# Gate rows inside the shared expert's last step, one chunk's sums under its down product, and a second-layer load order

## The chip, the cores and the metric

The kernel runs on one core of a Trainium2 chip. Its engines are TensorE (PE, weight loads PEld), VectorE (DVE), ScalarE (ACT), GpSimd (POOL) and SyncE (SP), which here only issues transfers. The metric is the device time of one execution in microseconds, as the median of several runs.

## What the kernel computes

Two layers over 256 latent tokens and 256 context tokens of width 1024, all in float32. Each layer modulates and normalizes the tokens, attends in two ways, merges and projects, then runs a mixture of experts with one shared expert. The part that matters here, cut from the reference:

```python
mod = (silu_c @ ada_w[l] + ada_b[l])[:, None, :]      # six vectors of 1024, two streams (latent, context)
sh_a, sc_a, g_a, sh_f, sc_f, g_f = jnp.split(mod, N_MOD, axis=-1)
...
def grouped_moe(h, router_w, router_b, lp):
    ...                                               # two experts of 16 per token, weights `combine`
    out = (jax.nn.silu(h @ lp['sh_w_gate']) * (h @ lp['sh_w_up'])) @ lp['sh_w_down']
    for e in range(N_EXPERTS):
        he = jax.nn.silu(h @ lp['moe_w_gate'][e]) * (h @ lp['moe_w_up'][e])
        out = out + combine[:, e:e + 1] * (he @ lp['moe_w_down'][e])
    return out
x = x + g_f * y                                       # the last layer has the 256 latent tokens alone
```

## The kernel before

Every engine has its own hand-written list of instructions; semaphores order them. A helper `after(engine, event, key)` makes an engine wait for a named event, and everything behind it on that engine waits too. Line numbers here are those of the profile.

**Modulation.** The modulation matrix of a layer comes in twelve chunks (1024 rows by 512 columns, 2 MB), named by layer and number: (1,3) is the fourth of layer 1. `ada_work` on VectorE adds, for each of eight row blocks and each stream, a scaled block to a sum of 128 x 512 (lines 1755 and 1758; 16 sums for a chunk of two streams). When a chunk's sums are done, `ada_columns` on TensorE (line 604) adds them over the partitions, and `ada_bias` on VectorE (line 1725) adds the bias. The sums are spread over other work by the table `ADA_PLAN`: for each phase it names the chunks and how many sums go into each step. Chunks (1,2) and (1,3) use the same buffer, so the first sum of (1,3) waits for the column product of (1,2).

**Shared expert** (phase "sh"). Four steps f = 0 to 3. In each TensorE makes a gate product and an up product (line 891: 8 matmuls of 512 columns in layer 0, of 256 in layer 1; the trace shows a float32 matmul as two records); ScalarE makes a tanh (line 1486); VectorE makes two products (lines 2103 and 2107). The router's table of jobs is made meanwhile. Then come `gate_rows`: the vector g_f is turned into rows by a diagonal matrix on VectorE (`gate_diagonals`, line 1890: four blocks for each stream and half) and a product with ones on TensorE (line 615); ScalarE copies the result (line 1386). The diagonal buffer has room for one stream; the second stream's diagonals wait for TensorE. Last are the down products (line 908, two per tile of 128 tokens; four tiles in layer 0, two in layer 1). ScalarE copies them out (line 1494), VectorE multiplies by the gate rows and adds to the tokens (lines 2277 and 2278). In layer 0 the plan puts 12, 10 and 10 sums of chunks (1,2) and (1,3) into the steps f = 1 to 3; in layer 1 none.

On TensorE the order after the loop over f is: columns of step 2, `gate_rows`, columns of step 3, down products. On VectorE it is: sums of step 3, `gate_diagonals`, bias, then the four tiles.

**Routed experts.** Tokens are sorted by expert into main memory; a job is up to 128 sorted rows (layer 0) or 64 (layer 1) with one expert; layer 1 has 16 jobs in this run. A table in SBUF holds for each job the expert and the first row; it has 32 places, and those past the last job name expert 0. Job n uses buffers j = n mod 2: three weight slots (gate, up, down, 2 MB each) and one for the rows. In layer 1 (`experts_narrow`) ScalarE rounds each gate and up weight to a high part (lines 1576 and 1579, four pieces), VectorE makes the low parts of three pieces in place in the slot (line 2169) and GpSimd that of the fourth (line 2433). TensorE runs, for job n: up of job n, gate of job n+1 (lines 1024 and 1025, both named so), the turned hidden rows (lines 1050 and 1052), the turned rows of job n+2 (lines 1008 and 1010), and the down product (line 1063). The hidden rows come from VectorE (line 2212), after ScalarE has copied half of the up product (line 1623), which stands in ScalarE's list behind three pieces of the next up weight. A loop `Fori` runs two jobs per turn; the last turn stands alone.

SyncE issues the transfers in the order of its list, `experts(l)` for both layers. It waits for the job table, loads register values from it, waits for the two slots (last out projection weight, shared up weight), and issues gate, up and down of job 0 (line 1159), the rows of jobs 0 and 1 (line 1164), and gate, up, down of job 1. In the loop, for job n:

```python
gate_over(i, j)    # TensorE's gate of job n is over
load_w(ex, j, 0)   # gate of job n+2
up_over(i, j)      # TensorE's up of job n is over
load_w(ex, j, 1)   # up of job n+2
...                # rows of job n+4 (line 1218)
down_over(i, j)    # TensorE's down of job n is over
load_w(ex, j, 2)   # down of job n+2
...                # result rows of job n (line 1223)
```

Of the kernel before, what the change touches and what calls it, by code (L numbers as in the profile page):

```python
# [29 lines left out]
P = 128  # L30
# [7 lines left out]
DEPTH = 2  # L38
# [14 lines left out]
NE, EPG, NG = 16, 4, 4  # L53
FE = 512
KF = FE // P
# [112 lines left out]
def mod_streams(l, n):  # L168
# [9 lines left out]
            ("merge", 1): ([(1, n) for n in (6, 7, 8, 9)], [2] * 16),  # L178
            ("out", 0): ([(0, 11), (1, 0), (1, 1)], [8] * 6 + [0] * 2),
            ("out", 1): ([(1, 10), (1, 11)], [6, 6, 4, 0]),  # L180
            ("sh", 0): ([(1, 2), (1, 3)], [0, 12, 10, 10]),
            ("sh", 1): ([], [0] * 4)}


FIRST_PE = 3 * P
# [78 lines left out]
def build(nc, A, book):  # L264
    ctx = ExitStack()
    with ctx:
# [273 lines left out]
        def chunk_done(l, name, product_key):  # L540

            book["chunk_done", (l, name)] = ("pe_" + product_key[0], product_key)
# [16 lines left out]
        def _(pe):  # L559
# [322 lines left out]
            def shared(l):  # L882
                nt = nq_of(l)
                n = nt * P
                w = [chunk(pe, l, x).rearrange("p (k n) -> p k n", k=KD) for x in ("shg", "shu")]
                for f in range(KF):
                    for j in range(2):
                        key = ("sh", l, f, j)
                        ps = bank_open(pe, key)
                        for k in range(KD):  # L890
                            last = mm(ps[:, 0:n], w[j][:, k, f * P:(f + 1) * P], HT[:, k, 0:n], start=(k == 0), stop=(k == KD - 1))  # L891
                        product(last, key)
                        chunk_done(l, ("shg", "shu")[j], key)
                    if f == 0:
                        places(l)
                    if f == 1:
                        job_rows(l)
                ada_columns(l, "sh", KF - 2)
                gate_rows(l, 1)
                ada_columns(l, "sh", KF - 1)  # L900
                w = chunk(pe, l, "shd").rearrange("p (k n) -> p k n", k=KF)
                after(pe, "dve_sh", (l, KF - 1))
                for t in range(nt):
                    for h in range(2):
                        key = ("shd", l, t, h)
                        ps = bank_open(pe, key)
                        for k in range(KF):
                            last = mm(ps[:, :], HET[:, k, t * P:(t + 1) * P], w[:, k, 512 * h:512 * (h + 1)],
                                      start=(k == 0), stop=(k == KF - 1))
                        product(last, key)  # L910
                        chunk_done(l, "shd", key)

            def experts(l):

# [174 lines left out]
        def _(sp):  # L1089
# [53 lines left out]
            def experts(l):  # L1143
                e = lambda name: sem(f"{name}{l}")
                nq = nq_of(l)
                sp.wait_ge(e("tab_ready"), 1)

                before_last = sp.value_load(TAB[0:1, 65:66], min_val=1, max_val=TURNS - 1)

                def rows(j, n):  # L1150
                    r = sp.value_load(TAB[0:1, 32 + n:33 + n] if isinstance(n, int) else TAB[0:1, bass.ds(n + 32, 1)], min_val=0, max_val=SORTED)
                    return r

                def weights(j, n):
# [24 lines left out]
                load_rows(1, 1)  # L1179

                for x, s in enumerate((0, 1, 4)):
                    chunk_free(sp, *last_in_slot[l, s])
                    load_w(ex[1], 1, x)

                for j in range(2):
                    sp.nop().then_inc(e(f"y_stored{j}_"), 16)

                sp.nop().then_inc(e("e_y"), 2)
                for n in range(2):
                    sp.wait_ge(e("e_in_done"), n + 1)  # L1190
                    load_rows(n, n + 2)

                def gate_over(i, j):
                    sp.wait_ge(e("e_piece"), 24 * i + (12 * j + 4) if l == 0 else 16 * i + (8 * j + 4))

                def up_over(i, j):
                    sp.wait_ge(e("e_piece"), 24 * i + (12 * j + 8) if l == 0 else 16 * i + (8 * j + 8))

                def down_over(i, j):
                    if l == 0:  # L1200
                        sp.wait_ge(e("e_piece"), 24 * i + (12 * j + 16))
                    else:
                        sp.wait_ge(e("e_down"), 2 * i + (j + 1))

                def turn_of(i, more):
                    for j in range(2):

                        here = sp.snap(rows(j, 2 * i + j))
                        if more:
                            ex = sp.snap(weights(j, 2 * i + (2 + j)))  # L1210
                            r = sp.snap(rows(j, 2 * i + (4 + j)))
                            gate_over(i, j)
                            load_w(ex, j, 0)
                            up_over(i, j)
                            load_w(ex, j, 1)

                            sp.wait_ge(e("e_in_done"), 2 * i + (j + 3))
                            sp.dma_start(HE[j][0:ROWS[l], :], Hs[bass.ds(r, ROWS[l]), :]).then_inc(e(f"he_loaded{j}"), 16)
                            down_over(i, j)
                            load_w(ex, j, 2)  # L1220

                        sp.wait_ge(e("e_y"), 4 * i + (2 * j + 4))
                        sp.dma_start(Ys[bass.ds(here, ROWS[l]), :], YB[j][0:ROWS[l], :]).then_inc(e(f"y_stored{j}_"), 16)
                with sp.Fori(0, before_last) as i:
                    turn_of(i, True)
                turn_of(before_last, False)
                for j in range(2):
                    sp.wait_ge(e(f"he_loaded{j}"), 16 * before_last + 32)
                sp.wait_ge(e("y_stored1_"), 16 * before_last + 32)
                sp.nop().then_inc(e("experts_over"), 1)  # L1230

# [6 lines left out]
            for l in range(DEPTH):  # L1238
                for cl, name, s in layer_chunks(l):
                    if name == "back":  # L1240
                        x_back(l)
                        continue
                    load(cl, name)
                    if (cl, name) == (0, "ada0"):
                        row_loads()
                    if (cl, name) == (0, "ada2"):
                        token_loads()
                experts(l)
            for t in range(LTILES):
                after_layer(sp, DEPTH - 1, t)  # L1250
                sp.dma_start(A["out"][0, t * P:(t + 1) * P, :], X[:, t, :]).then_inc(sem("out_stored"), 16)
# [424 lines left out]
        def _(dve):  # L1676
# [561 lines left out]
            for l in range(DEPTH):  # L2238
# [25 lines left out]
                route_places(l)  # L2264
                shared(l, 1)
                route_table(l)
                for f in range(1, KF):
                    if f > 1:
                        shared(l, f)
                    ada_work(l, "sh", f)  # L2270
                gate_diagonals(l, 1)
                if l == 0:
                    ada_flush(*ADA_PLAN["sh", l][0][-1])
                after(dve, "act_gate", (l, 1, 1 if l < DEPTH - 1 else 0, 1))
                for t in range(nq_of(l)):
                    after(dve, "act_ys", (l, t, 1))
                    link(tt(YS[:, t, :], YS[:, t, :], GATE[:, t // LTILES, :], ALU.mult))
                    sig(tt(X[:, t, :], X[:, t, :], YS[:, t, :], ALU.add), "dve_ysx", (l, t))
                    after(dve, "dve_ysx", (l, t))
                (experts if l == 0 else experts_narrow)(l)  # L2280
                combine(l)

# [208 lines left out]
```

## Time and profile before

| | us |
|---|---|
| median of 3 runs (1738.67 to 1757.6) | 1747.0 |
| the profiled execution | 1747.64 |
| its span, first to last instruction | 1745.4 |
| TensorE busy in it | 1554.3 (89%) |
| VectorE busy | 1055.5 (60%) |
| ScalarE busy | 742.4 (43%) |
| GpSimd busy | 508.0 (29%) |

Times in the rows are microseconds from the start of the span. Busy shares are averages over stages with different limits; the stages of the change are the shared expert of layer 0 (581 to 695), that of layer 1 (1379 to 1428) and the routed experts of layer 1 (1429 to 1727).

### The profile page before, as it was taken

What the parts mean: (1) busy time and instruction counts of PE and PEld (TensorE: products, weight loads), DVE (VectorE), ACT (ScalarE), POOL (GpSimd) and SP (SyncE); (2) the same over time, 40 slices, a digit from 0 to 9 for tenths busy, and PEclk for the clock granted to TensorE, in tenths of its full rate; (3) what the DMA queues carried; (4) which work ended last, traced back from release to release, by engine and by line L of the source; (5) the groups of instructions that cost most, each with busy time, mean ns of one, the idle gap of its engine ahead of it and who ended that gap; (6) DMA issues with size and microseconds to landing.
All of it is one profiled execution on the core that took longest, in us unless ns stands there. A gap on an engine that the chain in (4) does not pass through costs nothing.

```text
span 1745.4 us, 19822 instructions
## 1 busy us (share of the span) xinstructions
PE 1554.3 (89%) x6674; PEld 1072.7 (61%) x6674; DVE 1055.5 (60%) x1723; ACT 742.4 (43%) x1155; POOL 508.0 (29%) x453
## 2 busy tenths in 40 slices
PE   7999898799999978999999749979889988999994
PEld 2776566566745633888888547646786754555551
DVE  5575478545466353988888466427555536566662
ACT  2432255411101102888888454225320125667661
POOL 1665600001001100444444357640010103334340
PEclk9999999899999798999999879989899989999997
DMA  9331400213273225799999383230256367999992
GB/s 388 161 121 36 162 32 1 97 48 145 76 310 126 94 107 222 279 399 408 401 407 410 121 325 116 90 145 1 97 193 271 138 258 288 368 410 401 407 368 84
DMA packets 36627, 371.50 MB, mean 213 GB/s; under 512 B 4304, under 2 KB 4432, under 8 KB 16720
## 3 DMA queue, kind: packets, MB, share of 16 engines
q1 hardware_dynamic: 32672, 356.47, 51.6%
q0 software_dynamic: 3600, 13.11, 2.0%
q8 instruction: 40, 0.66, 0.1%
q10 hardware_dynamic: 288, 1.05, 0.1%
q14 instruction: 27, 0.22, 0.0%
HBM read 349.11 MB, written 21.50 MB: 212 GB/s over the span
## 4 chain that ended last, share of the span: by engine, by line
PE 61%; DMA 10%; DVE 9%; POOL 6%; issue 5%; ACT 5%; SPq 2%; ACTq 0%; POOLq 0%; DVEq 0%
PE PS L954 5%; DMA W<-in_moe_w_gate 5%; PE PS L956 5%; PE PS L955 5%; PE PS L829 5%; PE PS L891 5%; PE PS L815 4%; PE PS L666 2%; PE PS L803 2%; PE PS L805 2%; PE PS L804 2%; PE PS L668 2%; PE PS L667 2%; PE PS L650 2%; ACT HT_R L1576 2%
## 5 line engine op out<-in xcount | busy, mean ns | idle before, releaser
L956 PE MATMUL PS<-VS_R,HT_R 128*128 128x512 f32 x384 | 151.2, 394 | 0.0
L1504 ACT ACTIVATE VS_R<-W 128x1024 fp32r<-128x1024 f32 x128 | 132.7, 1064 | 29.2 <-PE PS L956 25.5
L2406 POOL TENSOR_TENSOR W_R<-W,VS_R 128x1024 fp32r<-128x1024 f32 x32 | 81.3, 2541 | 196.0 <-ACT VS_R L1504 196.0
L2121 DVE TENSOR_TENSOR W_R<-W,VS_R 128x1024 fp32r<-128x1024 f32 x96 | 121.0, 1302 | 15.4 <-ACT VS_R L1504 14.5
L954 PE MATMUL PS<-VS_R,OT_R 128*128 128x512 f32 x256 | 101.9, 398 | 0.0
L1025 PE MATMUL PS<-W_R,OT_R 128*128 128x512 f32 x256 | 101.2, 395 | 0.0
L955 PE MATMUL PS<-W_R,OT_R 128*128 128x512 f32 x256 | 100.2, 391 | 0.0
L803 PE MATMUL PS<-X_R,KTD_R 128*128 128x512 f32 (+1 forms) x256 | 92.3, 360 | 4.0 <-issue 3.9
L1973 DVE TENSOR_TENSOR W_R<-W,KTD_R 128x1024 fp32r<-128x1024 f32 x32 | 38.9, 1224 | 85.5 <-ACT KTD_R L1456 85.5
L1408 ACT ACTIVATE STG<-PS,MB 128x512 f32<-128x512 f32 (+1 forms) x96 | 59.2, 617 | 72.1 <-DVE MB L1904 58.0
L2387 POOL TENSOR_TENSOR QT<-STG 128x512 f32<-128x512 f32 (+1 forms) x16 | 23.2, 1451 | 228.4 <-DVE STG L1988 228.4
L2433 POOL TENSOR_TENSOR W_R<-W,HT_R 128x1024 fp32r<-128x1024 f32 x16 | 45.4, 2836 | 149.1 <-ACT HT_R L1576 149.1
L667 PE MATMUL PS<-W_R,X_R 128*128 128x512 f32 x224 | 88.4, 395 | 0.0
L804 PE MATMUL PS<-HT_R,KTD_R 128*128 128x512 f32 (+1 forms) x256 | 87.3, 341 | 0.0
L805 PE MATMUL PS<-X_R,W_R 128*128 128x512 f32 (+1 forms) x256 | 87.2, 341 | 0.0
L891 PE MATMUL PS<-HT,W 128*128 128x512 f32 (+1 forms) x256 | 86.8, 499 | 0.0
L815 PE MATMUL PS<-OT,W 128*128 128x512 f32 (+1 forms) x256 | 85.7, 487 | 0.0
L2169 DVE TENSOR_TENSOR W_R<-W,HT_R 128x1024 fp32r<-128x1024 f32 x48 | 56.0, 1221 | 48.6 <-ACT HT_R L1576 48.6
L2169 DVE TENSOR_TENSOR W_R<-W,VS_R 128x1024 fp32r<-128x1024 f32 x48 | 64.1, 1364 | 33.2 <-ACT VS_R L1579 33.2
L1576 ACT ACTIVATE HT_R<-W 128x1024 fp32r<-128x1024 f32 x64 | 62.5, 1046 | 49.8 <-DMA W<-in_moe_w_gate 47.1
L1463 ACT ACTIVATE STG<-PS 128x512 f32<-128x512 f32 (+1 forms) x32 | 15.7, 490 | 158.2 <-PE PS L805 158.2
L956 PEld LDWEIGHTS PS<-VS_R,HT_R 128*128 128x128 f32 x384 | 73.1, 190 | 15.9
(307 smaller groups left out, 3873.5 us busy)
## 6 DMA issues: line engine op xcount, KB each, us to landing
W<-in_moe_w_gate SPq DMA_DIRECT2D x32, 2048.0 KB, 10.0
W<-in_moe_w_up SPq DMA_DIRECT2D x32, 2048.0 KB, 14.6
QT<-in_moe_w_down SPq DMA_DIRECT2D x16, 2048.0 KB, 9.3
KTM<-in_moe_w_down SPq DMA_DIRECT2D x16, 2048.0 KB, 9.6
W<-in_ada_w SPq DMA_DIRECT2D x12, 2048.0 KB, 13.4
W<-in_w_g SPq DMA_DIRECT2D x8, 2048.0 KB, 8.0
VS<-in_ada_w SPq DMA_DIRECT2D x6, 2048.0 KB, 7.7
KTM<-in_ada_w SPq DMA_DIRECT2D x5, 2048.0 KB, 12.0
```

The source lines that it names most:

```text
L667: mm(ps[:, :], XHI[:, k, xs], wl[:, k, :], start=False, stop=False)
L803: mm(ps[:, 0:n], GHI[j][:, k, :], XHI[:, k, 0:n], start=(k == 0), stop=False)
L804: mm(ps[:, 0:n], GHI[j][:, k, :], XLO[:, k, 0:n], start=False, stop=False)
L805: last = mm(ps[:, 0:n], wl[:, k, :], XHI[:, k, 0:n], start=False, stop=(k == KD - 1))
L815: last = mm(ps[:, 0:n], w[:, k, b * P:(b + 1) * P], OT[:, j, k, 0:n], start=(k == 0), stop=(k == 3))
L891: last = mm(ps[:, 0:n], w[j][:, k, f * P:(f + 1) * P], HT[:, k, 0:n], start=(k == 0), stop=(k == KD - 1))
L954: mm(ps[:, :], xh[:, xs], wh[:, ws], start=first, stop=False)
L955: mm(ps[:, :], xh[:, xs], wl[:, ws], start=False, stop=False)
L956: last = mm(ps[:, :], xl[:, xs], wh[:, ws], start=False, stop=final)
L1504: fn(HIGH[p], ESLOT[3 * j + x][:, 1024 * p:1024 * (p + 1)], ACT.Copy).then_inc(e("e_high"), 1)
L2121: tt(ELOW[3 * j + x][:, cols], ESLOT[3 * j + x][:, cols], HIGH[p], ALU.subtract).then_inc(e("e_low"), 1)
L2169: tt(ELOW[3 * j + x][:, cols], ESLOT[3 * j + x][:, cols], high[p], ALU.subtract).then_inc(e("e_low"), 1)
```

## The change

On TensorE `gate_rows` moves from behind the loop over f to between the gate and the up product of the last step. On VectorE the diagonals move up, ahead of the sums of step 2 and the shared products of step 3. The table gives 8 and 8 sums to the steps f = 1 and 2 (chunk (1,2)), none to f = 3, and 6, 6, 4 to new steps under the first three tiles of the down products (chunk (1,3)), with its column product behind the third tile. In layer 1 SyncE runs a list of its own, `experts_narrow`: gate and down of job 0 are issued when the first slot is free, up of job 0 when the shared up weight is used; and the loop asks for the gate weight of the other buffer, one job further on, before the rows and the down weight. The last turn of the loop thereby asks for one gate weight past the last job. Register values are loaded at the head of each job, four instead of three.

```diff
-            ("sh", 0): ([(1, 2), (1, 3)], [0, 12, 10, 10]),
-            ("sh", 1): ([], [0] * 4)}
+            ("sh", 0): ([(1, 2), (1, 3)], [0, 8, 8, 0, 6, 6, 4, 0]),
+            ("sh", 1): ([], [0] * 8)}
...
                         chunk_done(l, ("shg", "shu")[j], key)
+                        if (f, j) == (KF - 1, 0):
+                            gate_rows(l, 1)
...
                 ada_columns(l, "sh", KF - 2)
-                gate_rows(l, 1)
-                ada_columns(l, "sh", KF - 1)
                 w = chunk(pe, l, "shd").rearrange("p (k n) -> p k n", k=KF)
...
                         chunk_done(l, "shd", key)
+                    ada_columns(l, "sh", KF + t)
...
+            def experts_narrow(l):
...
+                after(sp, "pe_hT", ("hT", l, 1, streams(nq * P)[-1][0], 3))
+                ex = [expert(0), expert(1)]
+                chunk_free(sp, *last_in_slot[l, 2])
+                load_w(ex[0], 0, 0)
+                load_w(ex[0], 0, 2)
+                chunk_free(sp, *last_in_slot[l, 3])
+                load_w(ex[0], 0, 1)
+                sp.wait_ge(e("sorted_stored"), 2 * 16 * nq)
+                for j in range(2):
+                    load_rows(first_row(j), j)
+                for x, s in enumerate((0, 1, 4)):
+                    chunk_free(sp, *last_in_slot[l, s])
+                    load_w(ex[1], 1, x)
...
+                following = expert(2)
+                sp.wait_ge(e("e_piece"), 4)
+                load_w(following, 0, 0)
+
+                def turn_of(i, more):
+                    for j in range(2):
+
+                        here = first_row(2 * i + j)
+                        if more:
+                            ex = expert(2 * i + (2 + j))
+                            following = expert(2 * i + (3 + j))
+                            r = first_row(2 * i + (4 + j))
+                            sp.wait_ge(e("e_piece"), 16 * i + (8 * j + 8))
+                            load_w(ex, j, 1)
+                            sp.wait_ge(e("e_piece"), 16 * i + (8 * j + 12))
+                            load_w(following, 1 - j, 0)
+                            sp.wait_ge(e("e_in_done"), 2 * i + (j + 3))
+                            load_rows(r, j)
+                            sp.wait_ge(e("e_down"), 2 * i + (j + 1))
+                            load_w(ex, j, 2)
...
+                sp.wait_ge(e("ew_loaded0_"), 16 * before_last + 32)
...
-                experts(l)
+                (experts if l == 0 else experts_narrow)(l)
...
-                for f in range(1, KF):
-                    if f > 1:
-                        shared(l, f)
-                    ada_work(l, "sh", f)
+                ada_work(l, "sh", 1)
+                shared(l, 2)
                 gate_diagonals(l, 1)
-                if l == 0:
-                    ada_flush(*ADA_PLAN["sh", l][0][-1])
-                after(dve, "act_gate", (l, 1, 1 if l < DEPTH - 1 else 0, 1))
+                ada_work(l, "sh", 2)
+                shared(l, 3)
                 for t in range(nq_of(l)):
+                    ada_work(l, "sh", KF + t)
+                    after(dve, "act_gate", (l, 1, 1 if l < DEPTH - 1 else 0, 1))
                     after(dve, "act_ys", (l, t, 1))
...
+                if l == 0:
+                    ada_flush(*ADA_PLAN["sh", l][0][-1])
```

In layer 0 SyncE's list issues and waits as before; only helper functions of it are written out.

## Rows read from the trace of the kernel before

**Rows 1.** Timeline of PE, layer 0's shared expert: start, us, operation, idle before and releaser.
```profile
615.16 27.73 PE L891 MATMUL PS<-HT,W 128*128 128x512 f32 x64
...
656.99 6.00 PE L615 MATMUL PS<-STG,CST 128*128 128x512 f32 x8 [12.42 <-DVE STG L1890]
662.83 1.84 PE L604 MATMUL PS<-CST,RT 128*128 128x1 f32 x16
664.53 27.71 PE L908 MATMUL PS<-KTM,KTD 128*128 128x512 f32 x64
```

**Rows 2.** Timeline of DVE, same stretch.
```profile
616.52 6.70 DVE L1758 SCALAR_TENSOR_TENSOR RT<-W,CS,RT 128x512 f32<-128x512 f32 x10
...
644.68 0.88 DVE L1755 TENSOR_SCALAR RT<-W,CS 128x512 f32<-128x512 f32 x2 [12.07 <-PE PS L604]
...
648.84 0.69 DVE L2107 SCALAR_TENSOR_TENSOR KTD<-STG,PS 128x512 f32<-128x512 f32 x1
...
656.07 1.65 DVE L1890 TENSOR_SCALAR STG<-CST,MODS 128x128 f32<-128x128 f32 x8
...
694.24 1.23 DVE L2278 TENSOR_TENSOR X<-X,VS 128x1024 f32<-128x1024 f32 x1
```

**Rows 3.** Timeline of SP's queue, layer 0: first weight of the experts.
```profile
644.25 0.36 SPq L1159 DMA_DIRECT2D W<-in_moe_w_gate  x1
```

**Rows 4.** Timeline of DVE, layer 1: the job table is done.
```profile
1394.67 0.18 DVE L2095 CAST TAB<-PS 1x32 int32<-1x32 f32 x1
```

**Rows 5.** Chain of waits, layer 1: rows of job 0 from issue to landing.
```profile
1411.86 20.34 DMA OT<-sorted_h
```

**Rows 6.** Timeline of ACT, start of layer 1's experts.
```profile
1428.77 2.00 ACT L1576 ACTIVATE HT_R<-W 128x1024 fp32r<-128x1024 f32 x2 [2.62 <-DVE X L2278]
1433.69 0.60 ACT L1582 ACTIVATE OT_R<-PS 128x512 fp32r<-128x512 f32 x1 [2.92 <-PE PS L1010]
```

**Rows 7.** Timeline of SP's queue, layer 1's experts.
```profile
1409.80 0.35 SPq L1159 DMA_DIRECT2D W<-in_moe_w_gate  x1
...
1468.75 0.34 SPq L1159 DMA_DIRECT2D QT<-in_moe_w_down  x1
...
1505.82 0.34 SPq L1159 DMA_DIRECT2D QT<-in_moe_w_down  x1
...
1622.14 0.34 SPq L1159 DMA_DIRECT2D KTM<-in_moe_w_down  x1
1624.96 0.52 SPq L1223 DMA_DIRECT2D sorted_y<-STG  x1
1628.25 0.35 SPq L1159 DMA_DIRECT2D W<-in_moe_w_gate  x1
```

**Rows 8.** Stretches: length, busy us of PE, PEld, DVE, ACT, POOL; PE clock, DMA share, GB/s.
```profile
1428.80:1468.70 39.90, 28.96 (x93) 16.38 (x93) 29.73 (x24) 23.85 (x29) 13.83 (x5) 0.79 0.76 282
...
1484.50:1505.80 21.30, 19.16 (x61) 10.05 (x61) 13.24 (x14) 13.65 (x18) 8.19 (x3) 0.84 0.94 359
1505.80:1521.60 15.80, 15.80 (x61) 9.12 (x62) 8.47 (x10) 10.39 (x14) 5.17 (x2) 1.00 0.95 382
...
1571.70:1689.80 118.10, 112.05 (x421) 63.63 (x422) 75.73 (x79) 79.53 (x106) 46.99 (x14) 1.00 1.01 405
```

**Rows 9.** Timeline of PE, turned hidden rows of jobs 2 and 9.
```profile
1494.12 0.33 PE L1050 MATMUL PS<-CST,STG 128*128 128x128 f32 x1 [2.14 <-DVE STG L2212]
```
```profile
1630.44 0.33 PE L1050 MATMUL PS<-CST,STG 128*128 128x128 f32 x1 [0.83 <-DVE STG L2212]
```

**Rows 10.** DMA view: GB/s in 40 slices of 1606 to 1646; landing medians of 1571.7 to 1689.8.
```profile
GB/s 381 275 262 393 393 459 442 320 516 393 475 426 393 459 442 393 442 360 356 184 410 459 410 426 352 483 442 410 459 442 393 442 459 410 328 320 270 393 410 410
```
```profile
W<-in_moe_w_up SPq DMA_DIRECT2D x7, 2048.0 KB, 13.8
...
OT<-sorted_h SPq DMA_DIRECT2D x7, 256.0 KB, 11.2
```

**Rows 11.** Page, DMA issues: loads of 2 MB mostly alone in the queue.
```profile
W<-in_w_g SPq DMA_DIRECT2D x8, 2048.0 KB, 8.0
```

More of the change, by code:

```diff
@@ L1191, in experts @@
                     load_rows(n, n + 2)
[L1193 to L1199, printed above, removed]
-                    if l == 0:
-                        sp.wait_ge(e("e_piece"), 24 * i + (12 * j + 16))
-                    else:
-                        sp.wait_ge(e("e_down"), 2 * i + (j + 1))
                 def turn_of(i, more):
@@ L1211, in turn_of @@
                             r = sp.snap(rows(j, 2 * i + (4 + j)))
-                            gate_over(i, j)
+                            sp.wait_ge(e("e_piece"), 24 * i + (12 * j + 4))
                             load_w(ex, j, 0)
-                            up_over(i, j)
+                            sp.wait_ge(e("e_piece"), 24 * i + (12 * j + 8))
                             load_w(ex, j, 1)
@@ L1218, in turn_of @@
                             sp.dma_start(HE[j][0:ROWS[l], :], Hs[bass.ds(r, ROWS[l]), :]).then_inc(e(f"he_loaded{j}"), 16)
-                            down_over(i, j)
+                            sp.wait_ge(e("e_piece"), 24 * i + (12 * j + 16))
                             load_w(ex, j, 2)
@@ L1228, in experts, with expert, first_row, load_w @@
                     sp.wait_ge(e(f"he_loaded{j}"), 16 * before_last + 32)
+                sp.wait_ge(e("y_stored1_"), 16 * before_last + 32)
+                sp.nop().then_inc(e("experts_over"), 1)
+            def experts_narrow(l):
+                e = lambda name: sem(f"{name}{l}")
+                nq = nq_of(l)
+                sp.wait_ge(e("tab_ready"), 1)
+                before_last = sp.value_load(TAB[0:1, 65:66], min_val=1, max_val=TURNS - 1)
+                def expert(n):
+                    at = TAB[0:1, n:n + 1] if isinstance(n, int) else TAB[0:1, bass.ds(n, 1)]
+                    return sp.snap(sp.value_load(at, min_val=0, max_val=NE - 1) + NE * l)
+                def first_row(n):
+                    at = TAB[0:1, 32 + n:33 + n] if isinstance(n, int) else TAB[0:1, bass.ds(n + 32, 1)]
+                    return sp.snap(sp.value_load(at, min_val=0, max_val=SORTED))
+                def load_w(ex, j, x):
+                    sp.dma_start(ESLOT[3 * j + x], expert_w[x][bass.ds(ex, 1)].rearrange("o p n -> p (o n)")).then_inc(
+                        e(f"ew_loaded{3 * j + x}_"), 16)
+                def load_rows(r, j):
+                    sp.dma_start(HE[j][0:ROWS[l], :], Hs[bass.ds(r, ROWS[l]), :]).then_inc(e(f"he_loaded{j}"), 16)
+                after(sp, "pe_hT", ("hT", l, 1, streams(nq * P)[-1][0], 3))
[12 more added lines that the diff above has]
+                for j in range(2):
+                    sp.nop().then_inc(e(f"y_stored{j}_"), 16)
+                sp.nop().then_inc(e("e_y"), 2)
+                for j in range(2):
+                    r = first_row(j + 2)
+                    sp.wait_ge(e("e_in_done"), j + 1)
+                    load_rows(r, j)
[3 more added lines that the diff above has]
+                def turn_of(i, more):
+                    for j in range(2):
+                        here = first_row(2 * i + j)
[8 more added lines that the diff above has]
+                            sp.wait_ge(e("e_in_done"), 2 * i + (j + 3))
+                            load_rows(r, j)
+                            sp.wait_ge(e("e_down"), 2 * i + (j + 1))
+                            load_w(ex, j, 2)
+                        sp.wait_ge(e("e_y"), 4 * i + (2 * j + 4))
+                        sp.dma_start(Ys[bass.ds(here, ROWS[l]), :], YB[j][0:ROWS[l], :]).then_inc(e(f"y_stored{j}_"), 16)
+                with sp.Fori(0, before_last) as i:
+                    turn_of(i, True)
+                turn_of(before_last, False)
+                for j in range(2):
+                    sp.wait_ge(e(f"he_loaded{j}"), 16 * before_last + 32)
+                sp.wait_ge(e("ew_loaded0_"), 16 * before_last + 32)
@@ L2266, in _ @@
                 route_table(l)
-                for f in range(1, KF):
-                    if f > 1:
-                        shared(l, f)
-                    ada_work(l, "sh", f)
+                ada_work(l, "sh", 1)
+                shared(l, 2)
                 gate_diagonals(l, 1)
-                if l == 0:
-                    ada_flush(*ADA_PLAN["sh", l][0][-1])
-                after(dve, "act_gate", (l, 1, 1 if l < DEPTH - 1 else 0, 1))
+                ada_work(l, "sh", 2)
+                shared(l, 3)
                 for t in range(nq_of(l)):
+                    ada_work(l, "sh", KF + t)
+                    after(dve, "act_gate", (l, 1, 1 if l < DEPTH - 1 else 0, 1))
                     after(dve, "act_ys", (l, t, 1))
```

## The prediction

> **What bounds the kernel now.** The change touches two places: the shared expert of each layer, and the routed experts of layer 1. I read the chain of waits first (who works there), then each engine's timeline in those stretches, then the stretch table and the DMA view for the expert loop.
>
> Shared expert, layer 0. TensorE ends the gate and up products at 642.9 and starts the down products only at 664.5 [rows 1]; the 21.7 us between are VectorE's. It begins the sums of chunk (1,3) at 644.7, after 12 us of idling for the column product of chunk (1,2), does six, its own two shared products and the other ten, and makes the gate diagonals only at 656.1 [rows 2]; TensorE's gate rows wait for those, 12.4 us idle [rows 1]. The layer's experts begin after VectorE's last addition, at 695.5 [rows 2].
>
> Experts, layer 1. There are 16 jobs. Call step n what TensorE does between two down products: up of job n, gate of job n+1, hidden turned, down of job n. The down weights of job n+2 are asked for when step n's down is over, so those issues mark the ends: step 0 ends at 1468.7, step 2 at 1505.8, step 9 at 1622.1 [rows 7]. The loop has two bounds close to each other. From 1505.8 to 1521.6 TensorE is busy all of 15.8 us at granted clock 1.00: its floor for a step. From 1571.7 (step 6's end) to 1689.8 (step 13's) the seven steps take 118.1 us, 16.87 each, and the DMA share is 1.01 at 405 GB/s [rows 8]: there the transfers bind, 16.87 x 405 = 6.83 MB, three weights of 2.1 MB plus two of 0.26. In that stretch TensorE waits 0.83 us a step, for VectorE's hidden product [rows 9]. Step 2, 1484.5 to 1505.8, takes 21.3 at clock 0.84: a wait of 2.14 us, then a down product at the lower level [rows 8, 9].
>
> **Part 1: gate rows inside the last shared step, chunk (1,3) under the down products (layer 0).** Nothing is added or dropped; 32 sums go from 12, 10, 10 to 8, 8, then 6, 6, 4 under the down products. One product, 16 of the trace's matmul records, is 27.73/4 = 6.93 us [rows 1]; a sum is 0.67, eight diagonals 1.65, a shared step's second VectorE product 0.69 [rows 2]. New course, in the old times up to 615: gate product of the last step ends at 615.2 + 3 x 6.93 = 636.0. VectorE does 8 sums (to 621), its products of step 2 (to 630, behind TensorE's up product at 629), the first 8 diagonals (to 631.6): ready 4 us before TensorE asks. It then stands until TensorE's first gate rows free the diagonal buffer. The four gate-row products took 6.0 us with two such waits in them [rows 1]; without any they would be 4 x 2 x 0.43 = 3.5 (0.43 = 6.93/16, a record of 512 columns). I take 3.8, as one of the two handshakes overlaps. The last up product ends at 636.0 + 3.8 + 6.93 = 646.7. VectorE meanwhile: second diagonals to 638.8, 8 sums to 644.2, its first product to 644.9, the second after TensorE, 647.5. TensorE's column product of chunk (1,2), 1.8 us [rows 1], goes to 648.5, and the down products start there: 16.0 us earlier than 664.5. Inside them comes chunk (1,3)'s column product, 1.8, ahead of the last tile. Net 14.2.
>
> Cover: the 16 sums left (10.7 us) and the per-tile work lie in VectorE's idle time between tiles of 6.9 us; by the same count it ends the last sum at about 668, TensorE asks at 669. A miss of that cover costs up to 3 us. On SyncE's queue the first expert's loads wait for the up product: 644.3 [rows 3] becomes 648.2; the experts start at 681, so 33 us lie between. The second expert's gate load waits behind the last sum, 668.5; behind it in the queue stands the up load, and the third load still waits for the down products, as before. All are asked for before the experts start. VectorE's bias adds follow its last addition, 0.3 us, off ScalarE's path. **Layer 0: 14.2 us (bounds 11 to 16).**
>
> **Part 2: layer 1, the start.** The same move makes the down products begin 0.8 us earlier, for the diagonals no longer stand between. SyncE had register values at 1394.9 [rows 4] but sent the first weight at 1409.8 [rows 7], after the up product. Now gate and down weights leave at about 1397 and are in by 1408 (4.2 MB at 405 GB/s, 10.4 us), and only the up weight waits. So the rows of job 0, which landed at 1432.2 behind 6.3 MB [rows 5], have one weight ahead and land near 1420. ScalarE starts at 1428.8 - 0.8 = 1428.0 and no longer loses the 2.92 us it waited for those rows [rows 6]. Together 3.7: step 0 ends at 1465.0. Its own 40 us (clock 0.79 [rows 8]) are conversions on ScalarE and VectorE, which don't change.
>
> **Part 3: layer 1, the loop.** Per job SyncE now asks for up(n+2) after up(n), for the gate of job n+3 after gate n+1, then rows, down, store. The gate load thus has one more step of lead. It costs a fourth register load before the first issue: the store's issue and three took from 1624.96 to 1628.25 [rows 7], so about +0.9 us; the up load goes out some 7 us into a step, where it went at 6.6, but ahead of the gate instead of behind it.
>
> Step 2 was late because the gate of job 3 waited behind down of job 2: it goes out near 1450 now, and step 2 runs at the floor: 21.3 - 15.8 = 5.5 more. Steps 3 and on: at the floor while loads have lead. The up weights of job 3 should land 13.5 us after step 0's end (down 2 with an idle queue about 8 us, as such loads took [rows 11], with the store 8.6, then one weight at 2.1/0.43 = 4.9), and step 2's hidden product needs them at 15.8 + 2.5 (now they land about 3.3 into a step and the wait is 0.83 [rows 7, 9, 10]). Lead 4.8 us. A step at the floor uses 15.8 of the 16.87 that its transfers take, so the lead is gone after 4.8/1.07, some 5 steps; step 6 ends at 1465.0 + 6 x 15.8 = 1559.8, before at 1571.7. From there the transfers bind as now, 16.87 a step, and nothing more is won. **Layer 1: 11.9 us (bounds 8, if step 2 is cured by four fifths and no lead is left after it, and 20, the floor to the end).**
>
> The rate falls once per step, as the job's rows land (issue plus 11.2 us): to 262, 184 and 270 GB/s at the lowest in three steps, near 425 else [rows 10]; each dip loses about 0.75 us, and no order of the loads takes it away. I keep 16.87. The Trainium skill (SBUF — State Buffer, Door 1: The DMA port swizzle) has a rule for such a dip: a transfer to 64 partitions reaches 8 of the 16 ports, 218 GB/s instead of 436. By that rule an estimate for a step's transfers is 3 x 4.8 + 1.2 + 0.6 = 16.2 us, the lead would last to the end, and the time would be that of rival 2; the trace agrees in where the dip lies, not in the total.
>
> The 17th gate load, of no job, goes ahead of the last job's down weights: 4.9 us that lie in a cover of about 11 (that weight is used late in the step after next); if the cover is gone it costs 4.9.
>
> **Sum.** The profiled execution took 1747.64 (span 1745.4, 2.2 around it), next to the median of 1747.0. 1747.6 - 14.2 - 11.9 = 1721.5, on the median 1721.
>
> **Rivals.**
> 1. *Order counts for nothing: the transfers bind from the start.* For: share 1.01, same bytes plus 2.1 MB. Against: 0.94 to 0.95 until 1521.6, and step 0 with 0.76 [rows 8]. Then the loop gives only the earlier start, 3.7: 1747.6 - 14.2 - 3.7 = 1730.
> 2. *TensorE's floor to the end.* A deeper queue runs the transfers at the 425 seen between dips: 6.83/0.425 = 16.1. Steps then take about 15.8 to 16.1; step 13 ends at 1465.0 + 13 x 15.9 = 1672 instead of 1689.8. 1747.6 - 14.2 - 18 = 1715; at the full floor 1713. For: the rate between dips. Against: 16.87 in each of seven steps with no idle DMA [rows 8]. The estimate by the Trainium skill's port rule above comes out here too.
> 3. *VectorE's handshakes eat part 1.* If diagonals and sums come 3.5 us late in both places, part 1 gives 7: 1728.
> 4. *Slower: the granted clock falls in every step.* Place: TensorE's wait for the hidden product. At 0.83 us the clock stays 1.00; at 2.14, step 2, the step took 4.5 us more than today's 16.87 [rows 8, 9]. If the later first issue and the extra gate wait make each up land 1.3 us later, all steps 1 to 13 go that way: 13 x 4.5 - 18 = +40, 1787; with part 1 and the earlier start won, it decides from 4 such steps (17.9/4.5). Against: up is now ahead of gate, 4.9 us earlier in the queue.
>
> **How the numbers follow.** Forecast 0.60, rivals 0.16, 0.14, 0.06, 0.04. The forecast alone spans 1714 to 1729 (bounds of the parts). The runs before lie between 1738.7 and 1757.6, so about 1% (1729.5) is what can be told from no change. Rivals 1 and 3 lie at that line, half of them counted as no change, and noise puts a little of the forecast there: faster 0.77, same 0.19, slower 0.04. The range 1708 to 1734 takes in rivals 1 to 3 with some run noise.
>
> **What would show it.** In layer 0: gate rows between the last two shared products with under 1 us of waiting; first down product about 2 us after the last up product; TensorE's column product of (1,3) before the last tile without a wait. In layer 1: two weights out near 1397 minus 14; rows in before ScalarE's first piece; step 2 near 15.8 at clock 1.00; the gate weights landing a whole step before use; steps near 16.9 with share 1.0 from the sixth or seventh on. Wrong if the steps are not at the floor early (rival 1), stay there late (rival 2), or the first down product comes over 5 us after the last up.

## The result, and the profile after

The changed kernel takes 1737.6 us (median of 9 runs, 1728.7 to 1741.6), the kernel before 1749.9 (9 runs): ratio 0.9927, 95% interval 0.9901 to 0.9954. That is 0.7% faster where 1.5% was forecast; 1737.6 lies above the range of 1708 to 1734, and inside the 1% called no change. The profiled execution took 1733.0 us, its span 1730.8 at granted clock 0.949, against 1747.6 and 1745.4.

Layer 0's shared expert first: TensorE's timeline, which answers to [rows 1].

```profile
607.96 20.87 PE L891 MATMUL PS<-HT,W 128*128 128x512 f32 x48
628.66 3.97 PE L615 MATMUL PS<-STG,CST 128*128 128x512 f32 x8
632.47 7.03 PE L891 MATMUL PS<-HT,W 128*128 128x512 f32 x16
639.34 1.84 PE L604 MATMUL PS<-CST,RT 128*128 128x1 f32 x16
641.04 20.85 PE L908 MATMUL PS<-KTM,KTD 128*128 128x512 f32 x48
661.72 1.84 PE L604 MATMUL PS<-CST,RT 128*128 128x1 f32 x16
663.42 7.11 PE L908 MATMUL PS<-KTM,KTD 128*128 128x512 f32 x16
```

VectorE's timeline there, which answers to [rows 2].

```profile
629.72 1.73 DVE L1956 TENSOR_SCALAR STG<-CST,MODS 128x128 f32<-128x128 f32 x8 [5.39 <-PE PS L615]
...
658.21 2.74 DVE L1824 SCALAR_TENSOR_TENSOR RT<-W,CS,RT 128x512 f32<-128x512 f32 x4
...
672.53 1.23 DVE L2343 TENSOR_TENSOR X<-X,VS 128x1024 f32<-128x1024 f32 x1
```

The gate rows (L615) stand between two shared products, take 3.97 us and wait for nothing; the down products (L908) begin 1.5 us after the last up product. From the start of the products of step 2 to the end of the last addition it is 65.8 us, before 80.3: 14.5 less. This execution was 7.2 us ahead of before already when that stretch began (607.96 against 615.16); that is not the change's, and the ratio above averages over such differences.

SyncE's queue in layer 1's experts answers to [rows 7] (L1237 are the weights, L1241 token rows, L1288 the store).

```profile
1379.04 0.35 SPq L1237 DMA_DIRECT2D W<-in_moe_w_gate  x1
1379.48 0.38 SPq L1237 DMA_DIRECT2D QT<-in_moe_w_down  x1
1391.87 0.33 SPq L1237 DMA_DIRECT2D W<-in_moe_w_up  x1
...
1447.08 0.34 SPq L1237 DMA_DIRECT2D QT<-in_moe_w_down  x1
...
1510.20 0.34 SPq L1237 DMA_DIRECT2D QT<-in_moe_w_down  x1
...
1598.35 0.34 SPq L1237 DMA_DIRECT2D KTM<-in_moe_w_down  x1
...
1672.25 0.34 SPq L1237 DMA_DIRECT2D KTM<-in_moe_w_down  x1
```

The down loads mark the ends of steps 0, 4, 9 and 13. Gate and down weights leave 12.4 us ahead of the up weights, as foreseen. ScalarE's start answers to [rows 6]: its first rows piece no longer waits.

```profile
1409.70 2.00 ACT L1642 ACTIVATE HT_R<-W 128x1024 fp32r<-128x1024 f32 x2 [2.62 <-DVE X L2343]
1411.61 0.58 ACT L1648 ACTIVATE OT_R<-PS 128x512 fp32r<-128x512 f32 x1
```

The stretch table answers to [rows 8] (same columns): steps 1 to 4, steps 5 to 13, and steps 10 and 11 by themselves.

```profile
1447.10:1510.20 63.10, 63.10 (x241) 36.32 (x241) 41.46 (x44) 45.78 (x60) 25.83 (x8) 1.00 0.99 383
1510.20:1672.30 162.10, 148.94 (x541) 83.12 (x542) 94.91 (x99) 102.14 (x135) 61.21 (x19) 0.97 1.01 388
1598.40:1618.10 19.70, 17.57 (x61) 9.38 (x61) 10.55 (x11) 11.33 (x15) 7.70 (x3) 0.91 1.01 385
1618.10:1634.90 16.80, 16.02 (x61) 9.11 (x62) 10.57 (x11) 11.34 (x15) 5.88 (x2) 1.00 1.01 381
```

Steps 1 to 4 run at TensorE's floor: 63.1 us, all busy. Then 9 steps take 162.1 us, 18.0 each, with the DMA share at 1.01 and 388 GB/s where before had 405. Counted from the landing of the last scatter of layer 1's sorted rows (1397.2 before, 1378.8 after), the gain is 3.3 us at the end of step 0, 8.9 at step 2, 9.4 at step 4, and -0.8 at step 13: the loop gives back all that it won, and the last store comes 3.2 us later than before. The DMA view of two of these steps shows where the rate goes; it answers to [rows 10].

```profile
GB/s 492 360 459 442 360 455 270 266 287 283 262 455 311 463 455 369 500 410 410 492 393 426 442 336 250 270 274 426 328 258 422 447 414 467 414 430 442 377 475 459
...
W<-in_moe_w_up SPq DMA_DIRECT2D x2, 2048.0 KB, 17.2
W<-in_moe_w_gate SPq DMA_DIRECT2D x2, 2048.0 KB, 21.6
...
OT<-sorted_h SPq DMA_DIRECT2D x2, 256.0 KB, 19.8
```

Between the dips the rate is what it was. But where before had two or three slices of 1 us in a dip, the first dip here has five at 262 to 287 GB/s, and the second seven at 250 to 336 with one of 426 among them. The loads land 17 to 22 us after their issue, before 11 to 14: the queue is deeper. TensorE's waits for the hidden product have grown too, from 0.83 us [rows 9] to

```profile
1644.77 0.33 PE L1051 MATMUL PS<-CST,STG 128*128 128x128 f32 x1 [2.40 <-DVE STG L2278]
```

in step 12, whose down product then runs 8.78 us in place of 7.1.

### The profile page after: what moved, and what is told of

It reads as the page before. It is cut to its first block, busy times and chain, and to the rows that moved or that the text cites. A ratio compares the mean times of both kernels' runs of the same rounds, so it can differ in the third digit from the quotient of the medians.

```text
span 1730.8 us, 19875 instructions
## 1 busy us (share of the span) xinstructions
PE 1546.8 (89%) x6674; PEld 1069.9 (62%) x6674; DVE 1052.8 (61%) x1723; ACT 742.0 (43%) x1155; POOL 509.2 (29%) x453
## 4 chain that ended last, share of the span: by engine, by line
PE 66%; DVE 10%; DMA 7%; POOL 7%; issue 5%; ACT 3%; SPq 1%; ACTq 0%; POOLq 0%; DVEq 0%
PE PS L955 5%; PE PS L957 5%; PE PS L956 5%; PE PS L829 5%; PE PS L891 5%; DMA W<-in_moe_w_up 5%; PE PS L815 4%; PE PS L1064 4%; PE PS L666 3%; PE PS L803 2%; PE PS L804 2%; PE PS L805 2%; PE PS L908 2%; PE PS L668 2%; PE PS L667 2%
## 5 line engine op out<-in xcount | busy, mean ns | idle before, releaser
L2473 POOL TENSOR_TENSOR W_R<-W,VS_R 128x1024 fp32r<-128x1024 f32 x32 | 81.0, 2532 | 181.6 <-ACT VS_R L1570 181.6
L2187 DVE TENSOR_TENSOR W_R<-W,VS_R 128x1024 fp32r<-128x1024 f32 x96 | 120.7, 1299 | 15.5 <-ACT VS_R L1570 14.5
L2500 POOL TENSOR_TENSOR W_R<-W,VS_R 128x1024 fp32r<-128x1024 f32 x16 | 59.9, 3745 | 106.3 <-ACT VS_R L1645 106.3
L1425 ACT ACTIVATE STG<-PS 128x512 f32<-128x512 f32 (+2 forms) x56 | 30.6, 546 | 122.4 <-PE PS L668 82.6
L2402 POOL TENSOR_TENSOR RR<-RR,HALF 128x8 f32<-128x8 f32 (+3 forms) x56 | 75.2, 1343 | 4.7
## 6 DMA issues: line engine op xcount, KB each, us to landing
W<-in_moe_w_up SPq DMA_DIRECT2D x32, 2048.0 KB, 16.1
```

The source lines that it names most:

```text
L2187: tt(ELOW[3 * j + x][:, cols], ESLOT[3 * j + x][:, cols], HIGH[p], ALU.subtract).then_inc(e("e_low"), 1)
```

## The experiments

My theory after the result: a job's 64 token rows go into 64 partitions; such a load runs at about half rate, and with many loads open the 16 DMA engines have run apart when it comes (some are still at earlier loads while others are at the rows), so that its slow stretch grows. The rivals: the execution was an odd one; the gate load straight ahead of the rows does it; or the clock falls do it. Every time per step below is over steps 5 to 13, as the 18.0 above, and every ratio is to runs of the kernel before from the same round.

**Each part alone.** Part 1 alone keeps SyncE's old list:

```
-                (experts if l == 0 else experts_narrow)(l)
+                experts_old(l)
```

> Part 1 alone: layer 0's shared expert as after the change, SP's loads of layer 1 in the order of before. Theory (part 1 is worth what the two traces show, 80.31 - 65.80 = 14.5 us, and the whole of the change's shortfall lies in layer 1's new order): about 14 us less than before, ratio 0.992, and steps of layer 1 at 16.87 us from the fifth down-weight load to the fourteenth, as in before. Rival (the steps of 18.0 us after the change came from that execution, or from part 1 starting layer 1 earlier, not from the order): the steps are 17.5 us or longer here too.

Measured: 1740.8 us against 1748.2, ratio 0.9957 (0.9939 to 0.9975).

The order alone is the kernel before with the new list for layer 1:

> The new order of layer 1's loads alone, layer 0's shared expert as before. Theory (the deeper queue of the new order stretches each step to about 18.0 us once the lead is used up): the first down-weight load leaves about 3.4 us earlier after the routing table, the third about 9 us, and 9 steps of some 1.1 us too much take it back: within 3 us of before, ratio 0.998 to 1.002. Rival (the prediction's step: the transfers bind at 16.87 us a step, as before): 12 us less, ratio 0.993.

Measured: 1746.9, ratio 0.9989 (0.9964 to 1.0014). The stretch table, steps 5 to 13, of the order alone and of part 1 alone:

```profile
1525.90:1686.60 160.70, 151.84 (x541) 84.09 (x542) 94.27 (x99) 102.47 (x135) 60.80 (x19) 0.95 1.01 385
```
```profile
1524.20:1676.40 152.20, 145.46 (x541) 82.14 (x542) 97.18 (x100) 102.63 (x136) 61.26 (x18) 0.99 1.00 400
```

The order alone has 17.9 us a step, part 1 alone 16.9: the order makes the long steps, and no gain of it by itself is seen. Part 1's median gain, 7.4 us, is less than the 14 expected, so it ran a second time:

> Part 1 alone a second time, for another trace. Theory (the median of part 1 alone, 7.4 us below before where its trace showed 13.5 us, comes from executions in which some of the first steps of layer 1 run at a lowered clock): the scatter of layer 1's rows lands 12 to 15 us earlier than before again, and the time from there to the last store is 326 to 335 us. Rival (part 1 itself is worth 7 us in most executions): the scatter lands only some 7 us earlier.

Measured: 1736.4 against 1750.8, ratio 0.9924 (0.9894 to 0.9953). The scatter lands at 1384.9 (1383.7 the first time, 1397.2 before), and the last store is issued 325.1 us after it, where 326 to 335 were expected. Over all traces of this study it lands at 1384.1 on average in the ten with part 1 and at 1396.4 in the three without: 12.3 us. The first trace is of an execution of 1733.9 us in a spread of 1732.9 to 1745.8, so what the longer ones lose was not seen; the two medians put part 1 between 7 and 14 us.

**Rows over 128 partitions.** In the changed kernel, and in the kernel before:

```
-  sp.dma_start(HE[j][0:ROWS[l], :], Hs[bass.ds(r, ROWS[l]), :])
+  sp.dma_start(HE[j], Hs[bass.ds(r, P), :])
...
```

> The changed kernel with layer 1's loads of token rows made 128 rows into 128 partitions (512 KB) in place of 64 rows into 64 (256 KB); the additional 64 rows are not used, so the result is the same and more bytes move. Theory (the stretch at 250 to 290 GB/s in each step is the 64-partition rows load, whose packets run at half rate and, with the queue 15 to 22 us deep, meet weight packets of engines that lag): the stretch goes, and in spite of 256 KB more per step the steps fall from 18.0 to 16.0 to 16.6 us, some 12 to 18 us less than the changed kernel. Rival (the place of the rows load behind the next gate load, or a loss in the memory for many open transfers, whatever the partitions): steps stay at 18 us or grow by the 0.6 us that 256 KB take at 405 GB/s.

> The kernel before with layer 1's loads of token rows made 128 rows into 128 partitions; the additional 64 rows are not used. Theory (half-rate packets of 64-partition loads): the dip of 2.2 us in each step goes, worth about 1.1 us, against 0.6 us for the additional bytes, so steps go from 16.87 to 16.1 to 16.6 us and the kernel gains 3 to 8 us. Rival: steps grow by 0.6 us to 17.5, and the kernel loses some 8 us.

Measured: in the changed kernel 1720.1 us, ratio to before 0.9839 (0.9815 to 0.9863); in the kernel before 1765.9, ratio 1.0095 (1.0073 to 1.0117). The changed kernel so edited, steps 5 to 13, and the rate in 40 slices of 1598 to 1638:

```profile
1514.30:1661.70 147.40, 143.56 (x542) 81.71 (x541) 94.75 (x99) 103.08 (x135) 60.95 (x19) 1.00 1.01 427
```
```profile
GB/s 459 410 418 352 434 483 426 426 459 365 438 426 410 475 410 426 459 410 442 385 373 487 426 426 459 348 471 426 459 442 393 410 475 410 426 459 320 467 442 410
```

More bytes, fewer microseconds: 16.4 a step at 427 GB/s, and no stretch below 300. The kernel before so edited, where I had expected 16.1 to 16.6 and the rival says 17.5, has 18.4 us a step, in pairs:

```profile
1596.00:1617.70 21.70, 19.10 (x61) 10.12 (x61) 14.93 (x13) 12.89 (x17) 8.03 (x3) 0.84 0.89 375
1617.70:1633.50 15.80, 15.80 (x61) 9.12 (x62) 8.24 (x10) 10.16 (x14) 3.83 (x1) 1.00 0.95 382
```
```profile
PE PS L1050 <- DVE STG L2212: 10.5, 4, 2.7
```

The second fence is the view of TensorE's waits (total, times, longest). DMA share 0.89: the transfers no longer bind. In every second step TensorE waits up to 2.7 us for VectorE's hidden product, the clock falls, and the step takes 21.7, as step 2 did before [rows 8, 9]. So in the old order wide rows lose: VectorE's work falls unevenly on the steps, 14.9 us in one and 8.2 in the next. Why it settles into pairs I have not tried.

**The same bytes in two 64-partition transfers.**

```
   sp.dma_start(HE[j][0:ROWS[l], :], Hs[bass.ds(r, ROWS[l]), :])
+  sp.dma_start(HE[j][64:P, :], Hs[bass.ds(r, ROWS[l]), :])
...
```

> The changed kernel with each 64-row load issued twice, into partitions 0 to 63 and into partitions 64 to 127, so that a step moves the same 512 KB for rows as the 128-row version, in two transfers of 64 partitions. The second copy is not used. Theory (the partitions that one transfer spans decide): the slow stretches stay, twice as many bytes in them, and steps are 18 to 20 us. Rival (the extra bytes, their place in the queue or another by-effect made the 128-row version quick): 16.4 to 16.6 us a step.

Measured: 1760.0 us, ratio 1.0045 (1.002 to 1.0069).

```profile
1519.40:1702.60 183.20, 158.15 (x542) 85.64 (x542) 94.43 (x99) 101.97 (x135) 60.94 (x18) 0.92 0.99 361
```

20.4 us a step, a little over the 18 to 20 expected, with the bytes of the kernel that took 16.4: what counts is the partitions that one transfer spans.

**How deep the queue is, and what stands ahead of the rows.** The following gate load moves behind the down load (the diff, gate last); or it only changes places with the rows load (rows first):

```
   load_w(ex, j, 1)
-  sp.wait_ge(e("e_piece"), 16 * i + (8 * j + 12))
-  load_w(following, 1 - j, 0)
   sp.wait_ge(e("e_in_done"), 2 * i + (j + 3))
   load_rows(r, j)
   sp.wait_ge(e("e_down"), 2 * i + (j + 1))
   load_w(ex, j, 2)
+  sp.wait_ge(e("e_piece"), 16 * i + (8 * j + 12))
+  load_w(following, 1 - j, 0)
```

> The changed kernel with the load of the following gate weights issued behind the down weights in place of ahead of the rows, about 4 us later in the step, so that fewer loads stand open. Theory (with more loads open the DMA engines run farther apart, and the slow stretch of a rows load grows from 2.2 us to 4 to 8 us): landing times fall to below 14 us, the slow stretch to 2.2 to 3.5 us, and steps to 16.9 to 17.3 us. Rival (open loads do not matter; what costs is that TensorE waits for the hidden product and the clock falls): 17.8 to 18.2 us.

> The changed kernel with the rows load issued just ahead of the following gate load in place of just behind it: the same loads, as many open. Theory (what counts is how many loads stand open): 17.5 to 18.2 us a step, as after the change. Rival (the gate load straight ahead of the rows load collides with it): slow stretches of 2.2 us and 16.9 us a step.

Measured: gate last 1731.4 us, ratio 0.9889 (0.986 to 0.9918); rows first 1736.8, ratio 0.9923 (0.9898 to 0.9949). Gate last, steps 5 to 13, step 11 by itself, and its DMA view of 1606 to 1646:

```profile
1524.30:1675.30 151.00, 145.22 (x541) 82.11 (x542) 93.54 (x98) 101.60 (x134) 59.38 (x18) 0.99 1.00 400
...
1624.70:1641.60 16.90, 16.03 (x61) 9.11 (x62) 10.70 (x12) 11.37 (x16) 6.70 (x2) 1.00 1.01 405
```
```profile
GB/s 426 475 393 332 336 250 377 459 426 393 475 393 426 475 328 492 442 410 442 442 291 315 262 442 393 475 360 442 492 377 442 336 500 459 410 426 459 274 283 295
...
KTM<-in_moe_w_down SPq DMA_DIRECT2D x2, 2048.0 KB, 9.2
...
OT<-sorted_h SPq DMA_DIRECT2D x2, 256.0 KB, 11.1
```

Rows first, steps 5 to 13, and its rate in 1606 to 1646:

```profile
1518.00:1681.00 163.00, 151.80 (x541) 84.02 (x541) 94.39 (x99) 102.36 (x135) 60.85 (x19) 0.95 1.01 382
```
```profile
GB/s 184 266 446 266 295 369 426 442 377 442 475 328 492 446 389 451 397 328 233 344 328 258 283 389 348 475 393 442 459 344 492 430 389 475 381 332 217 348 340 266
```

Gate last: landing times of before, dips of three slices, 16.8 us a step. Rows first: the dips stay long, 18.1 a step. In both the up weights stand straight ahead of the rows, so that neighbour doesn't do it. Nor does what is queued ahead of the rows alone: in rows first they land some 12 us after issue, nearly as before (11.2), but the down weights behind them after 12 to 16 (before 9.1). That leaves the loads open in all, which I call the depth of the queue. Gate last puts the gate load back behind the down load, where the kernel before has it too; no run changes the depth and keeps the order.

That the engines run apart shows in two places. The 64 packets of one rows load start within 2 us in the kernel before (1640.6 to 1642.1) and within 7 us in the changed one (1621.4 to 1628.1); packets of weights, 0.61 us each otherwise, take 0.8 to 1.1 us there until 1624.9. And after step 13, when little is issued any more, the engines end what is queued one after another. The busy share of the 16 engines in slices of 0.5 us, before (1689 to 1709) and changed (1672 to 1692):

```profile
DMA  9979799968999997978200000000000000000002
```
```profile
DMA  9897997979699699679734222120110100000000
```

Before, they all end within about 1 us of each other; in the changed kernel the last ends some 6 us after most of the others. So much is seen; what makes them run apart is not.

**The same bytes over 128 partitions.** First with the halves of a row 64 partitions apart:

```
+  sp.dma_start(HE[j][:, 0:512], Hs[bass.ds(r, 64), :].rearrange("r (h c) -> h r c", h=2))
...
```

> The changed kernel with the same 64 token rows per load (256 KB), laid into all 128 partitions as half rows of 2 KB; TensorE turns them with 4 transposes of 128x128 in place of 8. The result is the same. Theory (only the 64-partition landing costs, and the extra 256 KB of the 128-row version cost 0.6 us a step): 6.83 MB a step at the 427 GB/s of the 128-row version is 16.0 us, so the steps fall from 18.0 to between 15.8 and 16.1 us, and the kernel from 1720 us of the 128-row version to some 1714 to 1718 us. Rival (2 KB packets, or something else that the 128-row version brought, set its rate): 16.4 us a step or more, no better than 1720 us.

Measured: 1803.9 us, ratio 1.0312 (1.0288 to 1.0336), and 22.7 us a step: far off both. Steps 5 to 13, and the rate in 1598 to 1638:

```profile
1538.70:1742.80 204.10, 161.34 (x505) 86.64 (x505) 92.73 (x99) 101.97 (x135) 60.23 (x18) 0.87 0.82 303
```
```profile
DMA  9899799999993010949999989999999999510197
GB/s 262 266 502 379 299 475 410 393 442 459 410 426 131 33 66 33 229 168 385 412 297 299 303 295 406 330 346 348 426 426 442 410 442 410 246 66 33 66 197 164
```

For 3 us and more of each step only about a tenth of the 16 DMA engines is busy, at 33 to 66 GB/s: as much as two engines move, at 427/16 = 27 GB/s each. The Trainium skill (DMA: Bandwidth & Descriptors, Rules for kernel authors) says that the slowest dimension of the access pattern sets how many engines a DMA uses; here it is 2, and this trace agrees. So the halves go into neighbouring partitions instead, with the columns put in order by the copies that are there anyway:

```
+  sp.dma_start(HE[j][:, 0:512], Hs[bass.ds(r, 64), :].rearrange("r (h c) -> (r h) c", h=2))
+  fn(XS[j].rearrange("p (b h) n -> p b h n", h=2)[:, :, :, 0:64],
+     PS[j][:, :].rearrange("p (b r h) -> p b h r", b=4, h=2), ACT.Copy)
...
```

> As the half-row version, but with the two halves of a row in neighbouring partitions (row r in partitions 2r and 2r+1), so that the load is one run of 128 pieces of 2 KB over 128 partitions in order; ScalarE's and VectorE's copies put the columns in order. The result is the same. Theory (the half-row version was slow only because its outer dimension of 2 put the rows load on few DMA engines, 49 to 66 GB/s for some 4 us a step; spread evenly, the same bytes as after the change land without a half-rate stretch): 15.8 to 16.1 us a step, DMA at 420 GB/s or more, and a kernel of 1713 to 1718 us. Rival (half rows of 2 KB are slow however they are laid out): 16.6 us a step or more, slower than the 1720 us of the 128-row version.

> The version with half rows in neighbouring partitions, with the following gate load issued behind the down weights (few loads open). Theory (with no 64-partition rows load a deep queue costs nothing, and the early gate load keeps TensorE from waiting for the hidden product): no better than the version with the change's order, some steps at a lowered clock of 18 to 22 us, as in the 128-row version of the kernel before, and 1720 to 1745 us. Rival (a deep queue costs whatever the rows load does): faster than the change's order by 2 us or more.

Measured: 1713.9 us (5 runs, 1711.0 to 1716.7), ratio 0.9788 (0.9764 to 0.9812), the fastest of the study. With the gate load last 1729.8, ratio 0.9882 (0.9855 to 0.9909). The first, steps 5 to 13, with its DMA view of 1598 to 1638:

```profile
1517.00:1658.50 141.50, 140.49 (x506) 79.73 (x505) 94.46 (x99) 103.05 (x135) 60.54 (x19) 1.00 1.01 427
```
```profile
GB/s 393 385 483 373 463 426 410 393 459 459 442 393 475 426 377 459 426 358 494 391 444 426 410 389 447 459 459 393 459 442 393 442 426 346 522 375 461 442 360 389
...
OT<-sorted_h SPq DMA_DIRECT2D x3, 256.0 KB, 14.7
```

15.7 us a step: TensorE's floor, 0.1 lower than before through four transposes fewer. The queue is deep (14.7 us for rows) and costs nothing now. With the gate last it is 17.3 a step, with steps such as

```profile
1604.00:1623.80 19.80, 17.49 (x57) 9.25 (x58) 13.84 (x14) 14.27 (x19) 6.75 (x3) 0.91 0.96 379
```

at a lowered clock while the DMA engines have time to spare. So the change's order is the better one once the rows span all partitions. With 64-partition rows the shallower order has the shorter steps (16.8 against 18.0); its median is lower too (1731.4 against 1737.6), but the intervals of the two ratios overlap.

## Why the prediction was wrong

**Part 1, layer 0: right in its course.** 14.2 us forecast, 14.5 in the first trace, by the foreseen course: no waits at the gate rows, down products 1.5 us after the last up product, the last sums ended 0.8 us before TensorE asked (1 us forecast). Over all traces it is 12.3, within its bounds of 11 to 16; the two medians of part 1 alone say 7 to 14. So the size stays loose, and the near hit of 14.5 was in part luck.

**Part 2, the start: right in its course.** Step 0 ends 3.3 us earlier after the scatter; 3.7 forecast. But it varies from execution to execution: over all traces it ends 68.0 us after the scatter with the new list and 70.2 with the old, 2.2 less.

**Part 3, the loop: wrong, in the step "From there the transfers bind as now, 16.87 a step".** Step 2 was cured as foreseen, with 8.9 us at its end against 9.2. (What there is to cure varies too: step 2 ends 108.6 us after the scatter in the trace before the change and 99.8 after it, but 102.7 in the second trace of part 1 alone, which has the old list.) But I took the 16.87 as a property of the bytes, and it was one of the bytes and of the queue's depth, which the change raises. I had seen the dip, costed it at 0.75 us, and written that no order of the loads takes it away; I did not ask whether an order can make it longer. The steps took 18.0, with the transfers binding. Of that the lower rate makes 17.6 (6.83 MB at 388 GB/s); the rest is loads that stood open already when step 5 began, as 162.1 us at 388 GB/s are 62.9 MB and nine steps ask for 61.4. It shows from the second step on, long before they bind: the down loads of steps 1 to 4 land 10.2, 12.2, 14.4 and 16.3 us after issue, 2.0 more each time, not 1.07. So the lead is gone after step 4, not step 6, and 9 steps at 18.0 instead of 16.87 cost 10 us. The tail is longer with the new order as well: from step 13 to the last store 36.0 us, before 33.7 (the order alone 35.9, part 1 alone 33.5). Layer 1 loses 3.2 us after its scatter where 11.9 were to be won: 15.1 us, of which this execution's lead ahead of the change hides part.

**The rivals.** Rival 1 comes near the profiled time (1730 against 1733) for the wrong reason: the early steps do run at the floor. Rival 2, the floor to the end, is what the loop does once its rows span 128 partitions: 1713.9, forecast 1713 to 1715; but that is another kernel than the one forecast. By the Trainium skill's port rule (SBUF — State Buffer, Door 1: The DMA port swizzle) a transfer to 64 partitions reaches 8 of the 16 ports. The runs agree that this is the transfer that costs, but not with the 16.2 us a step worked out from the rule: steps took 16.87 with 64-partition rows and few loads open and 18.0 with many, and without such rows 6.83 MB at 427 GB/s make 16.0. I held the rule against the total of 16.87, where it should have been read as saying what stands in the way. Rival 3 did not show. Rival 4's mechanism is there in part: three of nine steps ran at a clock of 0.91 or 0.92. But the DMA share is 1.00 or 1.01 in them too, so here the transfers set the time, and without the long dips (rows 128 partitions wide: clock 1.00) the falls are gone. By itself it decides the old order with wide rows, 21.7 us in every second step.

## What to carry to other kernels

A rate measured under one depth of queue is not a constant: where an edit sends loads earlier, read what happens in the dips of the rate, and price them at the new depth. Before an order of loads is tuned, look for transfers that span half the partitions or leave DMA engines idle; here that repair was worth about twice the change (23.7 us by the medians, against 12.3), and with it the change's order was the better one, where without it the shallower order had the shorter steps. Wider loads in the old order made the kernel slower.

## What the runs showed of the hardware

- A 64-partition load of 256 KB slows the transfers around it, and longer with many loads open: the rate fell for 5 to 7 us, mostly to 250 to 290 GB/s, with rates near 425 around it, and for two to three with few open. Packets of weights took 0.8 to 1.1 us in it in place of 0.61.
- With many loads open the last of the 16 DMA engines ended the queue some 6 us after most of the others; with few open they ended within about 1 us.
- 512 KB into 128 partitions cost less than 256 KB into 64: 16.4 us a step against 18.0, in the same order of loads. As two 64-partition loads the same 512 KB made it 20.4; that two transfers into the two halves do not join agrees with the Trainium skill (SBUF — State Buffer, "Can I just issue two DMAs to hit both halves?").
- One outer dimension of 2 in a load's access pattern cut the rate to 33 to 66 GB/s and made the kernel 5% slower than with the same pieces in partition order (1803.9 against 1713.9).
